# RMS norms between stages in halves of 512 tokens, begun inside the last output tile, with the final norm and the norm behind it in one pass

**Profile.** The page is one execution under the profiler, slowest core; times in us unless marked ns, Lnnn a source line. Parts: engine busy times, 40 slices in busy tenths (PEclk is TensorE's granted clock), DMA queues, the critical chain, the costliest instruction groups (busy, mean ns, idle before and its releaser), DMA issues.

```text
span 3080.3 us, 34996 instructions
## 1 busy us (share of the span) xinstructions
PE 2777.5 (90%) x13113; PEld 2176.5 (71%) x13113; DVE 1675.0 (54%) x2177; ACT 1307.7 (42%) x1842; POOL 0.2 (0%) x4
## 2 busy tenths in 40 slices
PE   4899999997889988898987789998689999999996
PEld 2677777775667766676766567666567878888775
DVE  5688888887453055555554635554644434334344
ACT  4567666665224133333332435565424313223232
POOL 0000000000000000000000000000000000000000
PEclk7999999998889999999999889999799999999998
DMA  7211111110211111121221310000211111111111
GB/s 257 98 39 43 48 48 44 45 34 27 89 34 45 50 56 47 50 67 49 67 61 41 106 41 21 28 15 14 82 41 41 44 51 46 50 48 40 49 42 68
DMA packets 215821, 166.96 MB, mean 54 GB/s; under 512 B 9562, under 2 KB 203058, under 8 KB 215730
## 3 DMA queue, kind: packets, MB, share of 16 engines
q1 hardware_dynamic: 215530, 165.68, 17.3%
q10 hardware_dynamic: 200, 0.06, 0.0%
HBM read 153.14 MB, written 12.58 MB: 54 GB/s over the span
## 4 chain that ended last, share of the span: by engine, by line
PE 79%; DVE 8%; ACT 5%; DVEq 2%; issue 2%; SPq 1%; DMA 1%; ACTq 0%
PE PS L516 19%; PE PS L518 18%; PE PS L517 18%; PE PS L1012 4%; PE PS L1666 3%; PE PS L985 2%; PE PS L999 2%; PE PS L989 1%; PE PS L1621 1%; PE PS L1656 1%; PE PS L2155 1%; PE PS L2168 1%; DVEq L1808 1%; PE PS L2179 1%; DVE rest L507 1%
## 5 line engine op out<-in xcount | busy, mean ns | idle before, releaser
L516 PE MATMUL PS<-h_high,w_high 128*128 128x512 f32 x2144 | 858.8, 401 | 59.8 <-DVE h_low L583 18.9
L517 PE MATMUL PS<-h_low,w_high 128*128 128x512 f32 x2144 | 844.7, 394 | 0.0
L518 PE MATMUL PS<-h_high,w_low 128*128 128x512 f32 x2144 | 844.6, 394 | 0.0
L516 PEld LDWEIGHTS PS<-h_high,w_high 128*128 128x128 f32 x2144 | 408.7, 191 | 159.6 <-issue 62.7
L518 PEld LDWEIGHTS PS<-h_high,w_low 128*128 128x128 f32 x2144 | 407.7, 190 | 87.1
L517 PEld LDWEIGHTS PS<-h_low,w_high 128*128 128x128 f32 x2144 | 408.8, 191 | 81.8 <-issue 0.5
L538 DVE TENSOR_TENSOR w_low<-raw_weights,w_high 128x1024 fp32r<-128x1024 f32 (+2 forms) x159 | 182.9, 1155 | 216.3 <-ACT w_high L533 215.5
L533 ACT ACTIVATE w_high<-raw_weights 128x1024 fp32r<-128x1024 f32 (+2 forms) x159 | 158.6, 1001 | 243.8 <-PE PS L518 233.1
L765 DVE SCALAR_TENSOR_TENSOR residual<-PS,rest,residual 128x512 f32 (+1 forms) x112 | 83.3, 750 | 244.2 <-PE PS L518 240.5
L1088 ACT ACTIVATE residual<-PS,rest 128x1024 f32<-128x1024 f32 x128 | 141.4, 1110 | 174.3 <-DVE rest L1217 174.3
L2717 DVE SCALAR_TENSOR_TENSOR gated<-rest,gated 128x1024 f32<-128x1024 f32 x44 | 56.6, 1286 | 255.0 <-ACT gated L2686 255.0
(11 more groups left out here) (307 smaller groups left out, 3972.5 us busy)
## 6 DMA issues: line engine op xcount, KB each, us to landing
raw_weights<-in_w_in SPq DMA_DIRECT2D x59, 512.0 KB, 4.1
activations<-in_w_ada SPq DMA_DIRECT2D x16, 1536.0 KB, 7.0
raw_weights<-in_w_up SPq DMA_DIRECT2D x44, 512.0 KB, 3.9
raw_weights<-in_w_out SPq DMA_DIRECT2D x24, 512.0 KB, 4.1
rest<-in_ada_w SPq DMA_DIRECT2D x16, 576.0 KB, 4.9
activations<-in_ada_w SPq DMA_DIRECT2D x8, 1024.0 KB, 13.7
x_kept<-residual SPq DMA_DIRECT2D x2, 4096.0 KB, 13.3
residual<-x_kept SPq DMA_DIRECT2D x2, 4096.0 KB, 13.5
```

Of the source, the lines that this page charges most:

```text
L516: e.matmul(out_, wh[:, k, :], xh[:, k, cols], start=first, stop=False)
L517: e.matmul(out_, wh[:, k, :], xl[:, k, cols], start=False, stop=False)
L518: return e.matmul(out_, wl[:, k, :], xh[:, k, cols], start=False, stop=last_k)
```

**Old kernel.**

| what | value |
|---|---|
| time, median of 3 | 3085.14 us (3079.88 to 3085.21) |
| the profiled execution: its own time, span | 3082.07 us, 3080.3 us |
| PE busy | 2777.5 us (90%) |
| PE weight loads busy | 2176.5 us (71%) |
| DVE busy | 1675.0 us (54%) |
| ACT busy | 1307.7 us (42%) |
| share of the chain that ended last | PE 79%, DVE 8%, ACT 5% |
| mean granted clock of PE | 0.955 |

**Computes.**

```python
D = 1024; S = 1024                                   # one batch, 1024 tokens, fp32
def _rmsnorm(x, g):
    return x * rsqrt(mean(x * x, axis=-1) + 1e-6) * g

def first_block(x, c, positions, ...):
    for i in range(2):                               # i = 0 differential attention, i = 1 latent attention
        shift, scale, gate = split(silu(c) @ ada_w[i] + ada_b[i], 3)
        h = _rmsnorm(x, norm_g[i]) * (1.0 + scale) + shift
        y = mixer_i(h)                               # h @ w_in ..., attention, o @ w_out
        x = x + gate * y
    return _rmsnorm(x, final_norm_g)

def second_block(x, c, positions, ...):
    shift1, scale1, gate1, shift2, scale2, gate2 = split(silu(c) @ w_ada + b_ada, 6)
    h = _rmsnorm(x, g_mix) * (1.0 + scale1) + shift1
    # h @ w_in: spatial gating, stick-breaking attention, dilated windows
    x = x + (1.0 + gate1) * (concat([y_a, y_b, y_c]) @ w_out)
    h = _rmsnorm(x, g_ffn) * (1.0 + scale2) + shift2
    up = causal_dwconv(h @ w_up)                     # 2 x 2816 columns
    gate, val = split(up, 2)
    x = x + (1.0 + gate2) * ((silu(gate) * val) @ w_down)
    return _rmsnorm(x, g_final)
```

**Change tried.** The last tile of the three output projections `out0`, `out1` and `out2` is finished by a new class, `NormHalves`, in two halves of 512 tokens: evacuation, squares, sum, 1/rms, scaling and splitting are done for the first half and then for the second. The sum matmul of the first half stands inside the last output tile's matmuls, after its fifth k of the second half; that of the second half stands inside the next input projection, after its fourth k. The next projection's first two tiles go through all k for the first half of the tokens, and then for the second (`pe_two_tiles`), and the second of them has split buffers of its own (`next_split`). After `out1`, the final norm and the next norm become one pass: squares of x and of x times final_norm_g are summed side by side, the second 1/rms is made from the first, and x stays unscaled. The kept copy of x is then the unscaled one, with the first 1/rms kept beside it, and `out2` applies gain and 1/rms to each x tile before it adds to it (`tile_scale`).

```diff
@@ -202,6 +202,7 @@
     posi2 = view(sc_at + 8 * S, S).bitcast(I32)
 
     x_kept = nc.dram_tensor("x_kept", (NT, P, S), F32, kind="Internal").ap()
+    r_kept = nc.dram_tensor("r_kept", (P, S), F32, kind="Internal").ap()
 
     PS = ctx.enter_context(nc.psum_tensor("PS", [P, 8, HALF], F32))
...
@@ -614,23 +620,31 @@
 
         e.wait_ge(*ready)
         e.dma_start(x_kept.rearrange("t p n -> p t n"), XT[:, :, :]).then_inc(s["x_kept"], 16)
+        if turn:
+            e.wait_ge(*norm3.first_rstd)
+            e.dma_start(r_kept, RR).then_inc(s["x_kept"], 16)
 
     def fetch_x(e, turn, free):
 
-        e.wait_ge(s["x_kept"], 16 * turn + 16)
+        e.wait_ge(s["x_kept"], 32 * turn + 16)
         for sm, v in free:
             e.wait_ge(sm, v)
         e.dma_start(XT[:, :, :], x_kept.rearrange("t p n -> p t n")).then_inc(s["x_back"], 16)
+        if turn:
+            e.dma_start(RR, r_kept).then_inc(s["x_back"], 16)
 
 
     op_sems = [sem("op_" + n) for n in ("done", "out", "sq", "sq_used", "g_high", "g_low")]
     op_count = [0, 0, 0]
+    norm_mid = sem("norm_mid")
 
     class OutProj:
 
 
 
-        def __init__(self, weight, row0, kt, gate_at, squares, raw_free, split_free, src_ready, x_back, g2, early=0, early_ready=()):
+        def __init__(self, weight, row0, kt, gate_at, squares, raw_free, split_free, src_ready, x_back, g2, early=0, early_ready=(),
+                     final=None, rescale=False):
+            self.final, self.rescale = final, rescale
             self.kt, self.gate_at, self.squares = kt, gate_at, squares
             self.raw_free, self.split_free, self.src_ready, self.x_back, self.g2 = raw_free, split_free, src_ready, x_back, g2
...
@@ -720,9 +734,28 @@
                     wait(e, sm, v)
                 self.tile_pe(e, 0, 0, True)
                 self.tile_pe(e, 1, 1)
-            with e.Fori(1, 4) as it:
+            with e.Fori(1, 3) as it:
                 for j in range(2):
                     self.tile_pe(e, 2 * it + j, j)
+            self.tile_pe(e, 6, 0)
+            if self.halves is None:
+                self.tile_pe(e, 7, 1)
+            else:
+                self.last_pe(e)
+
+        def last_pe(self, e):
+
+            e.wait_ge(s["ws_low"], 7 + (self.tile + 1))
+            e.wait_ge(self.ev, 7 + (9 * self.b + 1))
+            for h in range(2):
+                for k in range(self.kt):
+                    last = mm3(e, banks(2 + h), split[1], k, self.g2, slice(h * HALF, (h + 1) * HALF),
+                               k == 0, k == self.kt - 1)
+                    if h == 1 and k == 4:
+                        self.halves.stat_pe(e, 0)
+                last.then_inc(self.done, 1)
+
+        halves = None
 
         def high(self, e, n, j, freed=True):
             split_high(e, self.raw(j), self.parts(j), (self.full[j], 8 * n + (self.fb[j] + 16 - 8 * j)),
...
@@ -730,8 +763,12 @@
 
         def tile_act(self, e, n, j, more):
             if self.squares:
-                e.wait_ge(self.ev, n + (8 * self.b + 3))
-                e.activation(SQ, sq_of(XT[:, bass.ds(n, 1), :]), ACT.Square).then_inc(self.sq, 1)
+                e.wait_ge(self.ev, n + (9 * self.b + 3))
+                last = e.activation(SQ, sq_of(XT[:, bass.ds(n, 1), :]), ACT.Square)
+                if self.final is not None:
+                    last = e.activation(SQ2, sq_of(XT[:, bass.ds(n, 1), :]), ACT.Square,
+                                        scale=VC[:, bass.ds(n + column[self.final], 1)])
+                last.then_inc(self.sq, 1)
             if more:
                 self.high(e, n + 2, j)
...
@@ -755,10 +792,18 @@
             with e.Fori(0, 3) as it:
                 for j in range(2):
                     self.tile_act(e, 2 * it + j, j, True)
-            for j in range(2):
-                self.tile_act(e, 6 + j, j, False)
+            self.tile_act(e, 6, 0, False)
+            if self.halves is None:
+                self.tile_act(e, 7, 1, False)
+
+        def tile_scale(self, e, n):
+            if self.rescale:
+                x = sq_of(XT[:, bass.ds(n, 1), :])
+                e.scalar_tensor_tensor(x, x, VC[:, bass.ds(n + column["final_norm_g"], 1)], RR, ALU.mult, ALU.mult)
+                e.drain()
 
         def tile_dve(self, e, n, j, more):
+            self.tile_scale(e, n)
             for h in range(2):
                 e.wait_ge(self.done, 2 * n + (16 * self.b + h + 1))
                 x = sq_of(XT[:, bass.ds(n, 1), h * HALF:(h + 1) * HALF])
...
@@ -768,8 +813,11 @@
             if more:
                 split_low(e, self.raw(j), self.parts(j), n + (self.tile + 2))
             if self.squares:
-                e.wait_ge(self.sq, n + (8 * self.bs + 1))
-                e.tensor_tensor(SQA, SQA, SQ, ALU.add).then_inc(self.squ, 1)
+                e.wait_ge(self.sq, n + (9 * self.bs + 1))
+                last = e.tensor_tensor(SQA, SQA, SQ, ALU.add)
+                if self.final is not None:
+                    last = e.tensor_tensor(SQA2, SQA2, SQ2, ALU.add)
+                last.then_inc(self.squ, 1)
                 e.drain()
 
         def vector(self, e):
...
@@ -786,12 +836,157 @@
                     for k in range(self.early, self.kt):
                         self.g_low(e, k)
             if self.x_back is not None:
-                e.wait_ge(s["x_back"], 16 * self.x_back + 16)
+                e.wait_ge(s["x_back"], self.x_back)
             with e.Fori(0, 3) as it:
                 for j in range(2):
                     self.tile_dve(e, 2 * it + j, j, True)
-            for j in range(2):
-                self.tile_dve(e, 6 + j, j, False)
+            self.tile_dve(e, 6, 0, False)
+            if self.halves is None:
+                self.tile_dve(e, 7, 1, False)
+                e.sem_inc(self.ev, 1)
+
+
+    class NormHalves:
+
+
+
+        def __init__(self, out, bank_at, gain, shift):
+            self.out, self.bank_at, self.gain, self.shift = out, bank_at, gain, shift
+            self.fused = out.final is not None
+            out.halves = self
+            self.ss, self.rr, self.hn, self.hs, self.nh = norm_sems
+            n = 2 + 2 * self.fused
+            self.bss, self.brr, self.bhn, self.bhs, self.bnh = norm_base(ss=2, rr=n, hn=2 * NT, hs=2 * NT, nh=2 * NT)
+            self.region = R12 if self.fused else RR
+            self.ready = (self.hs, self.bhs)
+            self.first_rstd = (self.rr, self.brr + n - 1)
+            self.x_final = (out.ev, 9 * out.b + 11)
+
+        def cols(self, h):
+            return slice(h * HALF, (h + 1) * HALF)
+
+        def stat_pe(self, e, h):
+            o = self.out
+            if h == 0:
+                e.wait_ge(o.ev, 9 * o.b + 9)
+            e.wait_ge(o.squ, 9 * o.bs + 8 + h)
+            n = 1 + self.fused
+            for i, x in enumerate((SQA, SQA2)[0:n]):
+                last = e.matmul(banks(self.bank_at + n * h + i), ones, x[:, self.cols(h)], start=True, stop=True)
+            last.then_inc(self.ss, 1)
+
+        def square(self, e, h):
+            o, c = self.out, self.cols(h)
+            e.wait_ge(o.ev, 9 * o.b + 10 + h)
+            last = e.activation(SQ[:, c], XT[:, 7, c], ACT.Square)
+            if self.fused:
+                last = e.activation(SQ2[:, c], XT[:, 7, c], ACT.Square, scale=col(o.final, 7))
+            last.then_inc(o.sq, 1)
+
+        def rstd(self, e, h):
+            c, n = self.cols(h), 1 + self.fused
+            e.wait_ge(self.ss, self.bss + h + 1)
+            e.activation(RR[:, c], banks(self.bank_at + n * h), ACT.Ln, bias=eps_c, scale=1.0 / D)
+            e.drain()
+            e.activation(RR[:, c], RR[:, c], ACT.Exp, scale=-0.5).then_inc(self.rr, 1)
+
+        def second_rstd(self, e, h):
+            c = self.cols(h)
+            e.wait_ge(norm_mid, h + 1)
+            e.activation(R12[:, c], R12[:, c], ACT.Ln, bias=eps_c, scale=1.0 / D)
+            e.drain()
+            e.activation(R12[:, c], R12[:, c], ACT.Exp, scale=-0.5).then_inc(self.rr, 1)
+
+        def high(self, e, h, t):
+            i, c = NT * h + t, self.cols(h)
+            e.wait_ge(self.hn, self.bhn + i + 1)
+            e.activation(HH[:, t, c], NB[t % 2][:, c], ACT.Identity, bias=self.shift(t)).then_inc(self.nh, 1)
+
+        def scalar(self, e):
+            self.square(e, 0)
+            self.rstd(e, 0)
+            self.square(e, 1)
+            if self.fused:
+                self.second_rstd(e, 0)
+            for t in range(NT):
+                self.high(e, 0, t)
+                if t == 3:
+                    self.rstd(e, 1)
+                if t == 5 and self.fused:
+                    self.second_rstd(e, 1)
+            for t in range(NT):
+                self.high(e, 1, t)
+
+        def evacuate(self, e, h):
+            o, c = self.out, self.cols(h)
+            e.wait_ge(o.done, 16 * o.b + 15 + h)
+            e.scalar_tensor_tensor(XT[:, 7, c], banks(2 + h), mod[:, 7 + o.gate_at:8 + o.gate_at], XT[:, 7, c],
```

(181 more changed lines are left out.)

35 lines of the change are left out of this document (16 added, 19 removed).

**Effect.** About level: a run takes 0.45% less time than it did.

The changed kernel took 3069.62 us (median of 8, 3066.07 to 3073.28), the kernel before 3085.18 us beside it (median of 8): ratio 0.9955, 95% interval 0.9943 to 0.9967, so 14 us saved, with 10 to 18 in the interval. The forecast was 35 us less, and the time lies 8 us above the upper end of its range, 3062 us. In the profiled executions the difference is 3082.07 - 3066.07 = 16.0 us.

The account below looks back on a forecast made before the run. PE was taken to carry most of the chain of waits, standing still at three seams. Gains of 6, about 24 and 5 us summed to about 35 us, giving 3050 us, range 3038 to 3062.

Parts of the forecast that it names:

- What the seams cost before: Three places between output and next input projection: PE gaps of 13.3, 40.5 and 13.0 us, with slow clock about 73 us.
- What is left behind the last matmul: After an output projection's last matmul: evacuation, scale, high and low parts remain, about 3 us at 0.75 us per DVE operation.
- the merged seam's terms: After out1: 2 + 7 + 2 + 5, and 2 for the second half, near 18 us against 40.5 + 2.4; about 24 gained.
- The hole of the second half: In the next input projection: ScalarE's Ln and Exp between high parts 3 and 4 open a PE bubble of about 3 us.
- The low clock: PE's slow clock after the three output projections before the change: about 2.5, 2.4 and 1.6 us, counted in the old cost.
- The prediction's sum: Gains of 6, about 24 and 5 us after out0, out1 and out2: about 35 us in all.
- DVE's pace: Next projection's start: DVE makes a half tile in about 1.45 us, PE eats six matmuls in 1.3; costs some 2 us.
- The rescaling: In out2: gain and 1/rms applied to x, about 1.2 us a tile on DVE, hidden in DVE's waits.
- The terms named for an outer seam: After out0 and out2: 3 left behind, 2 pacing, 1 sum matmuls, 3 bubble; together about 10 us, gaining 6 and 5.
- The chance of 0.95 for faster: Whole kernel: faster by over 0.2% has chance 0.95, within 0.2% 0.03, slower 0.02.
- The strongest way to slower: Chopped feeding keeps PE slow through three 96-matmul stretches, about 0.2 us each or 58 us, ending near 3090; slower 0.02.

**Why the prediction was wrong in size and right in direction.**

The main cause of the measured gain is the new form of the seam behind the second output projection, where two norms with a pass of squares between them became one pass, in halves. The changed kernel took 0.9955 of the time before, 14 us less. Measured from the last tile but one of the projection to the first work that all kernels share behind it, that seam fell from 105.30 to 89.74 us, 15.6 us. With that seam alone changed the ratio was 0.9936 (0.9913 to 0.9960); with the other two alone it was 1.0000 (0.9988 to 1.0012). No run has the single pass without the halves, or the halves without it. The row of the sum behind the separate pass of squares says what the single pass took away, in the kernel before:

```profile
1705.53 3.78 PE L558 MATMUL PS<-rest 128*128 128x512 f32 x4 [25.22 <-DVE rest L1883]
```

PE's wait of 25.22 us for this second sum, and the 3.78 us of the sum itself, are gone. Some of that came back as longer waits at this seam, told below. The halves alone shortened the two other seams by 2.1 and 3.0 us, so that most of the 15.6 us is the single pass, by this reading.

**What the seams cost before: right.** The prediction read 13.3, 40.5 and 13.0 us between the last matmul of a projection and the first of the next, and some 6.5 us of low clock behind. The whole gain had to come out of these 73 us, and the middle seam's 40.5 us were the largest part.

**What is left behind the last matmul: right.** It said about 3 us; the merged seam's terms stand without names in it, and the 7 among them fits this wait. PE's waits there are 3.13, 6.84 and 3.13 us.

**The hole of the second half: right in size and place, and short of its cause.** It said about 3 us (the 5 of the merged seam fits it there), since Ln and Exp of the second half stand between two high parts. PE waited 2.87, 4.47 and 2.88 us. But Ln and Exp take only 1.3 us: before them Ln itself waited 5.05 us in the first seam for the second half's sum, which stood late in PE's own order. With the sum issued two k earlier, and nothing else changed, Ln's wait fell to 2.33 us and PE's from 2.87 to 0.15 us, though Ln and Exp still stood in the same place. The Trainium skill's page TensorE: Matmul & The Clock Gate, section "Architectural detail: the array is 16× 32×32, not 1× 128×128", has ScalarE and VectorE as strict FIFO; the trace agrees, for the high part whose scaled input was there at 897.92 us stood behind Ln until 903.52.

**The low clock: the step that failed.** The prediction's sum booked the low-clock time before (2.5, 2.4 and 1.6 us) as saved, against none after, as if short waits left the clock alone. They did not. Behind waits of 2.87 and 1.81 us in the first seam the granted clock was 0.57 and 0.60 for 4 us, with 10 and 11 matmuls where 19 fit at full clock. At the same seam of the kernel before, the output tile that follows the first two had run at 1.00 from its start; so the low clock behind that last short wait is new. With PE's idle time filled by matmuls whose results nobody reads, the first two seams ran at clock 1.00 and were 3.1 and 5.2 us shorter, with the work on the other engines unchanged; the third went from 0.92 to 0.95 and gained 0.2 us. So the term put at nothing was worth 3.1, 5.2 and 0.2 us. That is 8 of the 14 us that the seams fell short by (20.6 gained against 35 forecast). The same page of the Trainium skill, section "Part 1: The HAM clock gate", says that "the default state is throttled, and activity releases the throttle"; the run with PE kept busy agrees, with a granted clock of 1.00 in both seams where it had been 0.94 and 0.90.

**Waits that had no term.** PE stood 3.80 us ahead of the first sum in the merged seam. The last tile's first half was evacuated only after the previous tile's double addition, five small operations on the gains and gates and two weight splits had left DVE, and its doubled squares and additions followed. The prediction has no term for it. It is about what the merged seam is short by beyond the clock (24 forecast, 15.6 measured, 5.2 back with PE filled), but no run took this wait away, so that its price is read from the trace and not shown. At the third seam the two first tiles now end closer together, so the next weights are waited for 5.64 us, where it was 4.96.

**DVE's pace: right.** In the changed kernel scaling and low part of a half tile mostly come every 1.51 us (the prediction had 1.45), while PE eats one in 6 x 0.227 = 1.36 us; in whole tiles DVE came every 2.57 us against 2.72 on PE. The halves turned DVE from the faster engine into the slower. What this costs by itself no run parts from the rest.

**The rescaling: right.** It took DVE 1.285 us a tile, where 1.2 was said, and hid: with the merged seam alone changed, the stage that holds most of it was 1.2 us shorter than before, 502.93 against 504.12 us.

**The sum put right.** With both causes taken away, the early sum and the filled waits together, the seams gave 36.6 us against the 35 of the sum, and the ratio was 0.9900 (0.9879 to 0.9921), 24 to 37 us. So the sum's figure was that of a kernel almost without low clock and without the hole; as the hole had been counted in it, the agreement is partly chance: what the hole gave back made up for waits that had no term. The terms named for an outer seam (3, 2, 1 and 3) add up to 9 us, where the sum took 10; that moves it by 2 us at most.

**What stays open.** Between the seams part of the gain was given back: latent attention took 1.2 us and, in a second trace, 4.3 us more than before; the mixers 2.8 us more in both traces of the changed kernel, and not in the four other kernels with the same code there. The number of matmuls is the same, and in both traces the mixers' loss lies in the 75 us around the end of the dilated windows, with a granted clock of 0.68 where the kernel before and the one with the merged seam alone have 0.77. Why the clock is lower there was not found. Whether the halves at the two outer seams are worth anything in the time is undecided: they shorten their stages by 5 us, and the time with them alone bounds it at 3.7. With PE's idle time filled the time fell by 28 to 39 us, more than the traces of that kernel account for.

The chance of 0.95 for faster held. The strongest way to slower, the low clock through all three stretches, named the right mechanism at the wrong size: the clock was low for part of each stretch, and its cost had its place in the likeliest case too. Its arithmetic does not come out either: 58 us on top of the 3050 forecast is 3108, and 3101 with the 6.5 us taken off that the sum had booked as low-clock time before, not 3090.

**What to carry to other kernels.**

When a long wait of PE is cut into short ones, count the low clock behind the short waits as a term of its own, priced from a low-clock stretch of the same trace, and do not book the old low-clock time as saved. Look in what order the other engines meet a wait: an operation whose input comes late stops everything in line behind it, so put the producer of that input (here the second half's sum, moved two steps) well ahead of its reader. Before halving tiles, compare both engines per piece: halves cost DVE 2 x 0.75 us an operation where the whole cost 1.28, which was enough to make it the slower side.

**What the runs showed of the hardware.**

PE went to its low level behind waits as short as 1.81 us: at 925.10 in the changed kernel, with clock 0.60 in the next 4 us. It did not always. In the kernel with PE's longer waits filled, a wait of 1.80 us at the same place was followed by clock 1.00. The length of the wait alone does not decide it, and neither does a busy stretch ahead of it: with the early sum alone, PE ran 17.6 us at clock 1.00 without a wait right up to the same wait of 1.81 us, and 0.57 followed. What decides stays open. These are the filled kernel's windows of 4 us on both sides of the wait.

```profile
919.00:923.00 4.00, 2.56 (x12) 1.73 (x10) 3.07 (x4) 2.01 (x3) 0.00 (x0) 1.00 0.00 0
923.00:927.00 4.00, 3.64 (x16) 3.00 (x17) 2.76 (x3) 3.76 (x4) 0.00 (x0) 1.00 0.48 133
```

The same code in a stage that no edit touches took 702.90 to 707.57 us from kernel to kernel (latent attention), and 704.23 and 707.36 us in two traces of one kernel: an effect of 2 us in one trace of this kernel proves nothing unless it repeats.
